# Routed experts on one core: half of the next block's gate products placed ahead of the present block's down products

## The edit

The product loop is taken out into `up_part`. A new `block_begin` makes the first four of the eight depths of a block's gate products; it is called for block b + 1 between the row transposes of block b + 1 and the down products of block b (and once for block 0 at the start). It waits for the first half of that block's `xT` and for that block's gate weights. `block_up` makes what is left. Banks, buffers and the number of products are the same, and no other engine's program is changed.

```diff
+            def up_part(p, part, k0, k1):
+                for k in range(k0, k1):
+                    for c in range(2):
+                        at = (part * KD + k) * FE
+                        ins = nc.tensor.matmul(rows_of(banks[2 + part][:, 0:FE], c), columns_of(moe["xT"][:, p, :], k, c),
+                                               moe["gu"][:, 2 * p + c, at:at + FE], start=k == 0, stop=k == KD - 1)
+                return ins
+
+            def block_begin(b, p):
+                needed = loads_needed(b)
+                pe.wait_ge(S("xT_done"), b * 2 + 1)
+                pe.wait_ge(S("we_gate_in"), needed)
+                up_part(p, 0, 0, KD // 2)
+
             def block_up(b, p):
                 needed = loads_needed(b)
                 pe.wait_ge(S("xT_done"), b * 2 + 2)
-                for part, name in enumerate(("we_gate", "we_up")):
-                    pe.wait_ge(S(f"{name}_in"), needed)
-                    for k in range(KD):
-                        ...
-                    ins.then_inc(S(("moe_gate", "up_through")[part]), 1)
+                up_part(p, 0, KD // 2, KD).then_inc(S("moe_gate"), 1)
+                pe.wait_ge(S("we_up_in"), needed)
+                up_part(p, 1, 0, KD).then_inc(S("up_through"), 1)
...
                 block_transposes(b + 1, 1 - p, gathers, 1)
+                block_begin(b + 1, 1 - p)
                 block_down(b, p)
             for half in range(2):
                 block_transposes(0, 0, 1, half)
+            block_begin(0, 0)
             block(0, 0, 1)
```

## The program it belongs to

```python
def expert_block(args):
    toks, ws, e = args
    xb = u_pad[toks]
    hid = jax.nn.silu(xb @ we_gate[e]) * (xb @ we_up[e])   # 1024 -> 256, twice
    return (hid @ we_down[e]) * ws[:, None]                # 256 -> 1024
y_slots = lax.map(expert_block, (slot_tok..., slot_w..., block_e))
routed = jax.ops.segment_sum(y_slots..., slot_tok, ...)
```

## Baseline

| | |
|---|---|
| time, median of 3 runs | 2312.22 us (2310.86 to 2315.0) |
| profiled execution, its own time | 2309.67 us |
| its span, first to last instruction | 2307.6 us |
| granted TensorE clock, mean | 0.974 of full speed |
| TensorE busy with products | 2173.7 us, 94% of the span |
| VectorE / ScalarE / GpSimd busy | 51% / 31% / 31% |
| HBM read | 326.19 MB; 47 loads each of gate, up and down weights, 1024 KB each |
| chain that ended last | TensorE 76%, DMA 10%, VectorE 8%, ScalarE 3% |
| transposes of rows (L1497) in a plain block | 0.66 and 0.60 us per half |
| hidden transposes (L1525) | 0.50 us per block |
| row copies of ScalarE (L2099) | 0.60 us each |
| copy of the hidden transposes by VectorE (L2760) | 0.42 us |

### One profiled run, no edit

The page is one execution under the profiler, slowest core; times in us unless marked ns, Lnnn a source line. Parts: engine busy times, 40 slices in busy tenths (PEclk is TensorE's granted clock), DMA queues, the critical chain, the costliest instruction groups (busy, mean ns, idle before and its releaser), DMA issues.

```text
span 2307.6 us, 31253 instructions
## 1 busy us (share of the span) xinstructions
PE 2173.7 (94%) x11876; PEld 1565.2 (68%) x11877; DVE 1185.3 (51%) x1778; ACT 720.2 (31%) x1114; POOL 708.3 (31%) x431
## 2 busy tenths in 40 slices
PE   6999999999899988999999999999899999988995
PEld 5877567788778766777777778875455555555554
DVE  4466654899861347688988563245421111211113
ACT  4335653333331343343344345123111111111112
POOL 3331123443343324333333326532122222222220
PEclk9999799999999999999999999999999999999998
DMA  4220132455531222322122212322888979999864
GB/s 158 74 92 2 64 101 82 146 186 179 206 135 60 83 68 83 90 74 74 56 73 74 73 55 110 110 96 93 324 272 272 313 260 331 360 342 382 274 173 135
DMA packets 160238, 353.72 MB, mean 153 GB/s; under 512 B 9457, under 2 KB 98545, under 8 KB 142097
## 3 DMA queue, kind: packets, MB, share of 16 engines
q1 hardware_dynamic: 142224, 297.18, 36.2%
q0 software_dynamic: 15680, 48.96, 9.0%
q10 hardware_dynamic: 2240, 6.29, 0.7%
HBM read 326.19 MB, written 34.60 MB: 156 GB/s over the span
## 4 chain that ended last, share of the span: by engine, by line
PE 76%; DMA 10%; DVE 8%; ACT 3%; issue 2%; POOL 1%; SPq 1%; ACTq 0%; DVEq 0%; POOLq 0%
PE bank L861 24%; PE bank L1518 11%; PE bank L1227 9%; PE bank L1539 6%; DMA arena<-in_we_gate 4%; PE bank L1141 3%; DMA arena<-in_we_down 3%; PE bank L1318 3%; PE bank L852 2%; PE bank L1325 1%; PE bank L979 1%; DMA arena<-in_w_up 1%; PE bank L870 1%; PE bank L871 1%; PE bank L1016 1%
## 5 line engine op out<-in xcount | busy, mean ns | idle before, releaser
L1518 PE MATMUL bank<-arena,hn 128*64 128x256 f32 x3072 | 350.5, 387 | 20.4 <-DMA arena<-in_we_gate 18.3
L1518 PEld LDWEIGHTS bank<-arena,hn 128*64 128x64 f32 x3072 | 235.3, 140 | 148.3 <-issue 53.9
L759 POOL TENSOR_TENSOR w_low_flat<-arena,in_high 128x1024 fp32r<-128x1024 f32 (+1 forms) x73 | 185.4, 2560 | 343.2 <-ACT in_high L1847 343.1
L2755 DVE TENSOR_TENSOR inv<-inv,bank 128x256 f32<-128x256 f32 x48 | 20.2, 421 | 338.2 <-PE bank L1518 338.2
L1539 PE MATMUL bank<-arena 128*64 128x512 f32 x768 | 175.4, 598 | 7.9 <-DVE arena L2760 7.7
L1227 PE MATMUL bank<-in_x,in_high 128*128 128x512 f32 x384 | 154.7, 403 | 0.0
L743 POOL TENSOR_TENSOR w_low<-arena,w_high 128x2048 fp32r<-128x2048 f32 x22 | 103.2, 4689 | 161.0 <-ACT w_high L1763 161.0
L1227 PE MATMUL bank<-in_x,w_low_flat 128*128 128x512 f32 x384 | 151.3, 394 | 0.0
L1227 PE MATMUL bank<-x_low,in_high 128*128 128x512 f32 x384 | 151.1, 393 | 0.0
L2767 DVE SCALAR_TENSOR_TENSOR sq<-bank,arena 128x512 f32<-128x512 f32 x96 | 72.1, 751 | 147.8 <-PE bank L1539 147.8
L861 PE MATMUL bank<-x_high,w_high 128*128 128x512 f32 x336 | 133.4, 397 | 1.9 <-POOL w_low L743 1.9
(11 more groups left out here) (478 smaller groups left out, 4877.4 us busy)
## 6 DMA issues: line engine op xcount, KB each, us to landing
arena<-in_we_gate SPq DMA_DIRECT2D x47, 1024.0 KB
arena<-in_we_up SPq DMA_DIRECT2D x47, 1024.0 KB
arena<-in_we_down SPq DMA_DIRECT2D x47, 1024.0 KB
arena<-in_w_in SPq DMA_DIRECT2D x38, 1024.0 KB, 5.4
arena<-in_w_ada SPq DMA_DIRECT2D x12, 2048.0 KB, 8.1
arena<-in_w_up SPq DMA_DIRECT2D x22, 1024.0 KB, 11.1
arena<-in_w_in SPq DMA_DIRECT2D x17, 512.0 KB, 5.3
arena<-in_w_out SPq DMA_DIRECT2D x4, 2048.0 KB, 10.1
```

Source lines behind the costliest of these rows:

```text
L759: pool_eng.tensor_tensor(in2_tile(j, "low"), in2_tile(j, "whole"), in2_tile(j, "high").bitcast(f32), ALU.subtract).then_inc(S("w_low"), 1)
L1518: ins = nc.tensor.matmul(rows_of(banks[2 + part][:, 0:FE], c), columns_of(moe["xT"][:, p, :], k, c), moe["gu"][:, 2 * p + c, at:at + FE], ...
```

## Forecast, written ahead of the run

TensorE was taken as the limit in most blocks, the weight loads in a few stretches. The terms -5.5 + 14 + 5.6 + 5 gave about +19 us, so 2331 us, range 2313 to 2349 us.

## Measured

The edit cost 1.0% of the run time.

The changed kernel takes 2339.27 us (median of 8 runs, 2332.05 to 2348.33); the kernel before, timed beside it, takes 2313.11 us (8 runs, 2310.81 to 2324.74). The ratio is 1.0103, 95% interval 1.0086 to 1.0119, which is about 24 us slower (26 us between the two medians). The profiled execution took 2340.63 us, its span is 2338.6 us (before 2307.6).

What follows compares the result with a forecast made beforehand.

Steps and rivals of the forecast that it cites:

- The rival: Routed stage: loads shift with TensorE, lost slack is not paid, only the VectorE gap counts: 2304.5 us; faster by over 0.2%: 0.12.
- The gain, 5.5 us: Ahead of each group of down products: TensorE's wait for VectorE's copy, 7.7 us, is filled; about 5.5 us outside load-bound stretches.
- Lost slack, four backlogs of 3.5 us, 14 us: At four gate-weight waits behind load backlogs: down products of about 3.5 us now run after the wait, adding 14 us.
- 5 us for loads just in time: Down loads released 1.75 us later, and waits for gate loads that used to land just in time: together 5 us more.
- Slow products behind the waits, 5.6 us: Products behind the two shorter gate waits, once lengthened, take about 10 instead of 7.1 us: 5.6 us more.

## Looking back

### Why the prediction was right, and where its sum was wrong

The prediction was a slower kernel, 2331 us with a range of 2313 to 2349 us and 78% for slower. Measured were 2339.27 us. Direction and range held, and so did the core of the mechanism: the wait for the next block's gate weights now stands ahead of the present block's down products. Most of the terms did not hold, and the cause behind the largest one was incomplete. All the terms that missed missed to the same side, so that the range held owes something to its width of 36 us. The rival, that the loads move along with TensorE and nothing is paid (2304.5 us), is refuted by the longer waits.

**The main cause.** The order of the loads decides it. SyncE issues gate, up and down of one run, then those of the next run. A down load may start only when the slot's last down products are through, and the next run's gate load stands behind it, even where its own slot is long free. So the time that counts runs from the end of a block's down products (taken as the start of the products behind them) to the first need of gate weights two blocks later. Before the change it is a whole block: down products ending at 1907.95 us, next need at 1920.13 us, 12.2 us. After it, it is the rest of the products and the transposes: from 1909.86 to 1916.74 us, 6.9 us. Around one wait the way from the end of the down products over the down load, 2.9 us of SyncE, and the gate load's landing took 13.05 us (1865.23 to 1878.28 us), 6.2 us more than the 6.85 us at which TensorE was ready. The chain ahead of each of the eight gate waits is of this kind, and gate waits rose from 18.3 to 43.8 us.

Three results carry this. With the same split of the products and an equally late release, but the down products ahead of the wait, the kernel took 2315.54 us, 1.0007 of the time before (0.9994 to 1.0020); the time from the release of the down slot to the need is 10.4 us there, and its gate waits, 25.6 us, lie between those of the other two. With all later loads cut to an eighth, the changed kernel still waited 16.4 us for gate weights, in eight blocks, and took 2296.04 us against 2279.37 us for the kernel before with the same cut. There the way from the down products to the landing takes 8.97 us around one wait (1816.15 to 1825.12 us): too long for 6.9 us, but not for 12.2 us, and the kernel before with short loads has no gate wait at all. Without the later down loads, but with gate and up loads whole, its gate waits fell to 3.6 us and its time, 2286.48 us, could no longer be told from the 2281.05 us of the kernel before without them. The Trainium skill, "DMA: Bandwidth & Descriptors", section "Anatomy of one DMA — SWDGE (gpsimd) path", says that a wait on a semaphore is served on the sequencer that issues a DMA, not by the DMA engines; the trace agrees, with SyncE's waits for down products at 189.5 us after the change and 96.7 us before.

**The gain, 5.5 us: mis-sized.** The prediction let the gap of 0.16 us ahead of each group of down products come back nearly whole. TensorE's wait for VectorE did fall, from 7.7 to 0.6 us. But a plain step became shorter by 0.04 us on average, 12.176 to 12.134 us, not by 0.16 us; over 39 steps that is 1.7 us. (With short loads it was 0.11 us.) The new gate products start right behind the transposes in few blocks: mostly a small gap stays, and in some blocks 0.2 to 0.45 us that the trace books on nothing.

**Lost slack, four backlogs of 3.5 us, 14 us, and 5 us for loads just in time: mis-sized, and put down to the wrong thing.** The prediction let four waits behind backlogs of loads grow by the length of the down products each, and gave 5 us to later down loads and to loads that used to land just in time. There are eight waits, not four longer ones, and together they cost 25.5 us more; the kernel before had six, as those of 0.59 and 3.21 us were not counted. The prediction took the landing of a load as fixed by such a backlog. The trace of the kernel before bears that out for its longer waits (five gate loads of 8.5 to 10.4 us follow one another ahead of the wait of 4.66 us), but in the changed kernel each wait ends with a single gate load. That 14 and 5 us came within 6.5 us of the 25.5 is thus in part luck. It named the later release of the down loads as a small matter of 1.75 us; it did not see that a gate load stands behind such a down load, so that the release and the need moved towards each other by 1.75 and 3.5 us, 5.2 us in all.

**Slow products behind the waits, 5.6 us: about right in size, not in its count.** The prediction let two more waits be followed by slow products, at 2.8 us each. From the start of the four gate depths behind a wait to the start of the products that follow the down products, the eight blocks took 1.4 to 2.7 us more than the 5.2 us of a plain block, 16.0 us together. Before, three blocks lost 2.7 to 3.0 us each in their gate and up products, 8.6 us together. So 7.4 us were added, by five more blocks that lose less each. The granted clock shows what this is. In the kernel after, the first products behind a wait of 6.20 us ran at 0.50 of full speed, the products that follow the down products at 1.00:

```profile
1878.28:1881.70 3.42, 3.42 (x16) 2.14 (x18) 0.00 (x0) 0.00 (x0) 0.00 (x0) 0.50 1.00 417
...
1885.74:1891.00 5.26, 5.26 (x50) 3.57 (x46) 0.75 (x1) 0.39 (x1) 1.80 (x2) 1.00 0.29 29
```

(The columns are the stretch, its length, busy time of the five engines with the number of instructions, granted clock, share of the DMA engines, GB/s.) In the kernel before the clock stayed at 1.00 behind a wait of 2.82 us; behind those of 3.21, 4.66 and 6.12 us it was 0.50. The Trainium skill, "TensorE: Matmul & The Clock Gate", section "What's actually happening", describes the throttled state as the default, which activity releases, with 1.2 and 2.4 GHz as its levels; these rows agree, with the lower level in the 3.42 us behind the wait and the full one 4 us later.

Summed over the stage: 25.5 us of waits and 7.4 us of slow products, less some 4 us of small gaps, about 1.7 us in plain blocks and the rest in the long ones, give the 28.5 us by which the 47 steps grew.

### What to carry to other kernels

A wait that is moved ahead of work makes that work unable to cover it, so ask of every wait that moves what the work behind it was hiding. Follow each load back to when its issue is allowed, through the whole order of the issuing engine: a load whose own buffer is free can stand behind one whose buffer is not, and then the slack is counted from that other buffer's release. A gap that ends in a wait need not be worth its length: here 0.04 us of 0.16 us came back in a plain block, as other small gaps stood in its place.

### What was not expected of the hardware

The length of a wait alone does not tell what the clock does behind it. In the kernel before the granted clock stayed at 1.00 of full speed behind a wait of 2.82 us, while in the changed kernel with short loads it stood at 0.52 of full speed in the 3 us behind a wait of 1.89 us, and at 1.00 behind one of 2.13 us.

A transfer of 128 KB took 5.5 us from issue to release of TensorE in the run with short loads (9.58 us for 1 MB in the full kernel; a down load stands ahead in both), so cutting the bytes to an eighth did not take the landing time away. SyncE needed 2.9 us from one run's down load to the next run's gate load, more than half of it for reading three numbers of the plan. And one more such reading with one more wait on TensorE, placed right ahead of the down products, lengthened every plain block by about 0.5 us, while the same kind of reading in the changed kernel left most plain blocks shorter than before.
